# Expert jobs: the first half's sums scaled one loop body later, and two low rows copied back to back

## The chip, the cores and the metric

The kernel runs on one core of one Trainium2 chip. The metric is the device time of one execution in microseconds (us), given as the median of a few runs. The engines of the core have queues of their own: TensorE (PE) multiplies matrices, VectorE (DVE), ScalarE (ACT) and GpSimd (POOL) work on elements, and SyncE (SP) issues most of the DMA transfers. They wait for each other through semaphores: `then_inc` counts one up when an instruction is done, `wait_ge` holds an engine's queue until a count is reached.

## The reference

One layer of an encoder: two attention groups, an output projection, and then a mixture of experts, in which the change lies. Each of 1024 tokens goes to 4 of 32 experts, and each expert computes, for its tokens,

```
a = xb @ w_mlp1[e] + b_mlp1[e]
return _clamped_swiglu(a) @ w_mlp2[e] + b_mlp2[e]
...
ys = ys * slot_gate[:, None].astype(ys.dtype)
return jax.ops.segment_sum(ys, slot_tok, num_segments=T + 1)[:T]
```

with w_mlp1 of 1024 x 2048 and w_mlp2 of 1024 x 1024 for each expert, all in float32. The last lines matter here: every row of an expert's result is scaled by its gate and added to its token's row of the output.

## The kernel before

The attention stages end at about 855 us of the profiled execution. The rest is `experts`: a loop over jobs, here 32. A job is one expert with up to 256 of its tokens in two halves of 128 rows. A body of the loop has three forms, chosen by a number read from a table at its start: "one" (only the first half has tokens, 18 jobs here), "few" (the second half has at most 64, 13 jobs), "two" (1 job).

The weights of a job come in 12 pieces of 1 MB, piece k of 0 to 11; pieces 0 to 7 are w_mlp1, 8 to 11 w_mlp2. To multiply in float32 each piece is split in two: ScalarE rounds it (the conversion, `whi`, L1909) and VectorE subtracts the rounded from the whole (the subtraction, `wlo`, L2017). TensorE then makes three products for each block (L2191 to L2193), 12 of them for a piece and a half; in a "few" body the second half costs two products, because low and high parts of its rows share one operand (L2188, L2189), and its sums come out in two parts, in partitions 0 to 63 and 64 to 127, that have to be added.

The split of piece k + 3 is issued while TensorE is at piece k, and there are four buffers for each part. So the conversion of a body's piece 3 has to wait until TensorE is done with piece 11 of the body before. In what follows, "conversion 3" or "subtraction 4" is the one for that piece of a body; VectorE's last two subtractions in a body are those of the next body's pieces 1 and 2.

Between the pieces stand the steps of the SwiGLU: VectorE adds the bias (`sg`, L2039) and forms the hidden rows (`lin`, L2044 and L2029; `hh`, L2024), ScalarE applies the activation, and TensorE turns the hidden rows over, 128 x 128 at a time (L2181), at piece 5 and at piece 8. TensorE's products of pieces 8 to 11 gather the first half's result in `y_ps`, the second half's in the banks of `gl_ps`.

At the end of a body stands `finish`. For the first half it waits for TensorE's last product and scales `y_ps` by the gates into `ys` (two activations, L1953). In a "few" body it then copies the upper 64 rows of the second half's two banks to `low` (L1949), VectorE adds them to the lower 64 rows (`few_finish`, L2091) and scales (L2095). There is one `low` buffer, so the second copy waits until the first addition is done.

GpSimd gathers the rows of the next jobs (L1836), spreads the bias row over the partitions (L1880, the broadcast, which reads SBUF and writes SBUF), adds the finished halves to the output with indirect DMAs (L1884), and, when these have been stored, copies the next job's gates to `idc` (`keep`, L1842 and L1843; counted in `idx_kept`). The very first gates are copied before its loop, behind a broadcast that waits for the first bias row:

```
pool.wait_ge(b1_landed, 16)
pool.partition_broadcast(b1[:, :], b1[0:1, :], channels=P).then_inc(b1_spread, 1)
...
pool.wait_ge(rows1.last_stored, 16 * 2)
keep(idc, idn, idx_kept)
```

Of the kernel before, what the change touches and what calls it, by code (L numbers as in the profile page):

```python
# [22 lines left out]
ALU = mybir.AluOpType  # L23
# [3 lines left out]
P = 128  # L27
# [1670 lines left out]
def experts(nc, a, first, rows1, jobs, v_dram, slot_dram, sums):  # L1698
# [4 lines left out]
    with ExitStack() as ctx:  # L1703
# [14 lines left out]
        sg = sb("sg", [P, 2, 512])  # L1718
        lin = sb("lin", [P, 2, 512])
        low = sb("low_rows", [FEW, 512])  # L1720
        gf = sb("g_few", [FEW, 512])
        hh = sb("hh", [P, 2, 512])
        ys = sb("ys", [P, 2, D])
# [23 lines left out]
        t_ready, t_hi, t_lo = pair("t_ready"), pair("t_hi"), pair("t_lo")  # L1747
        x0_ready, x0_hi, x0_lo = sem("x0_turned"), sem("x0_hi"), sem("x0_lo")
        x1_ready, x1_hi, x1_lo = sem("x1_turned"), sem("x1_hi"), sem("x1_lo")
        low_in, gf_in = sem("low_rows_in"), sem("few_summed")  # L1750
        y_stored, x_landed = pair("y_stored"), rows1.x_landed
        idx_landed, idx_held, idx_kept = sem("idx_landed"), sem("idx_held"), sem("idx_kept")
        dve_chain = sem("dve_chain5")
# [75 lines left out]
        def _(pool):  # L1829
# [15 lines left out]
            pool.wait_ge(rows1.idx_first, 16)  # L1845
            for half in range(2):
                gather(half)
            for half in (1, 0):
                pool.memset(ys[:, half, :], 0.0).then_inc(y_out[half], 1)
            pool.wait_ge(b1_landed, 16)  # L1850
            pool.partition_broadcast(b1[:, :], b1[0:1, :], channels=P).then_inc(b1_spread, 1)
            for half in range(2):
                pool.wait_ge(x_landed[half], 16)
            pool.wait_ge(rows1.last_stored, 16 * 2)
            keep(idc, idn, idx_kept)
            pool.wait_ge(idx_kept, 2)
            load_idx(1)
            pool.wait_ge(idx_landed, 16)
            pool.wait_ge(x0_ready, 1)
# [2 lines left out]
            with pool.Fori(0, n) as j:  # L1862
                pool.wait_ge(x1_ready, j + 2)
                pool.sem_inc(passed, 1)
                gather(1)
                pool.wait_ge(idx_kept, j * 2 + 2)
                pool.sem_inc(passed, 1)
                keep(idm, idn, idx_held)
                for half in range(2):
                    pool.wait_ge(x_landed[half], j * 16 + 32)  # L1870
                pool.wait_ge(idx_held, j * 2 + 2)
                pool.sem_inc(passed, 1)
                load_idx(j + 2)
                pool.wait_ge(idx_landed, j * 16 + 32)
                pool.wait_ge(x0_ready, j + 2)
                pool.sem_inc(passed, 1)
                gather(0)
                pool.wait_ge(b1_landed, j * 16 + 32)
                pool.sem_inc(passed, 1)
                pool.partition_broadcast(b1[:, :], b1[0:1, :], channels=P).then_inc(b1_spread, 1)  # L1880
                for half in range(2):
                    pool.wait_ge(y_out[half], j + 2)
                    pool.sem_inc(passed, 1)
                    pool.indirect_dma_start(out=sums[:, :],  # L1884
                                            out_offset=bass.IndirectOffsetOnAxis(ap=idc[:, half, 0:1], axis=0),
                                            in_=ys[:, half, :], in_offset=None, bounds_check=SEQ - 1,
                                            oob_is_err=False, compute_op=ALU.add).then_inc(y_stored[half], 16)
                for half in range(2):
                    pool.wait_ge(y_stored[half], j * 16 + 16)
                pool.sem_inc(passed, 1)  # L1890
                keep(idc, idm, idx_kept)
# [5 lines left out]
        @block.scalar  # L1897
        def _(act):
            act.preload_act_table(ACT.Gelu_apprx_sigmoid)
            act.sem_inc(g_out[0], 1)  # L1900
            act.sem_inc(g_out[1], 1)
            act.sem_inc(t_hi[1], 1)
# [37 lines left out]
                else:  # L1940
                    act.copy(xt_hi[:, 1, :, :], t_ps[:, :, :].rearrange("p b (k m) -> p (b k) m", m=P)).then_inc(x1_hi, 1)

            def finish(j, half, kind):
                await_bank(act, j, NP - 1, half, kind)
                act.wait_ge(idx_kept, j * 2 + 2)
                if half and kind == "few":
                    for q in range(2):
                        act.wait_ge(gf_in, j * 6 + (5 + q))
                        act.copy(low[:, :], gl_ps[FEW:P, q, 1, :]).then_inc(low_in, 1)  # L1949
                    return  # L1950
                for q in range(2):
                    src = y_ps[:, q, :] if half == 0 else gl_ps[:, q, 1, :]
                    ins = act.activation(ys[:, half, 512 * q:512 * q + 512], src, ACT.Copy,  # L1953
                                         scale=idc[:, half, 1:2].bitcast(F32))
                ins.then_inc(y_out[half], 1)

            def body(j, kind):
                halves = (0,) if kind == "one" else (0, 1)
# [14 lines left out]
                for k in range(NP):  # L1973
                    if k == 10 and kind == "one":
                        keep_x0(j + 1)
                    split(j, k + AHEAD)
                    if k in (1, 5) and kind == "few":
                        low_glu(j, k // 4)
                    if k in (2, 6):
# [7 lines left out]
                    if k == 8:  # L1987
                        if kind != "one":
                            keep_x0(j + 1)
                        for half in halves:  # L1990
                            keep_h(j, 1, half, kind)
                for half in halves:
                    finish(j, half, kind)

            for k in range(AHEAD):
                split(0, k)
            keep_x0(0)
            act.sem_inc(low_in, 1)
            n = job_count(act)
            with act.Fori(0, n) as j:  # L2000
                turn(act, body, j)

        @block.vector
        def _(dve):
# [6 lines left out]
            dve.sem_inc(t_lo[1], 1)  # L2011
            dve.sem_inc(x1_lo, 1)
            dve.sem_inc(gf_in, 1)

            def split(j, k):
                dve.wait_ge(hi_done, j * NP + (k + 1))  # L2016
# [71 lines left out]
            def few_finish(j):  # L2088
                for q in range(2):
                    dve.wait_ge(low_in, j * 6 + (6 + q))  # L2090
                    dve.tensor_tensor(ys[0:FEW, 1, 512 * q:512 * q + 512], gl_ps[0:FEW, q, 1, :], low[:, :], ALU.add  # L2091
                                      ).then_inc(gf_in, 1)
                dve.wait_ge(gf_in, j * 6 + 7)
                dve.wait_ge(idx_kept, j * 2 + 2)
                dve.tensor_scalar(ys[0:FEW, 1, :], ys[0:FEW, 1, :], idc[0:FEW, 1, 1:2].bitcast(F32), None, ALU.mult  # L2095
                                  ).then_inc(y_out[1], 1)

# [265 lines left out]
```

## Time and the profile before

| | |
|---|---|
| median of 3 runs | 2379.11 us (2378.57 to 2379.63) |
| the profiled execution | 2378.17 us |
| its span, first to last instruction | 2376.4 us |
| TensorE busy | 2277.4 us (96%) |
| VectorE busy | 1880.0 us (79%) |
| ScalarE busy | 1397.1 us (59%) |
| GpSimd busy | 594.4 us (25%) |
| granted TensorE clock, mean | 0.979 of 2.4 GHz |

The shares are means over stages with different limits. The change touches only the last 1520 us, where TensorE is nearly always busy; what remains there to win is the short stretches in which it waits, and what can be lost is any new one. So the profile is read here by TensorE's waits in the expert loop, and then by the timelines of the engines it waited for.

### The profile page before, as it was taken

How to read it: one execution, taken by the hardware profiler on the slowest of the kernel's cores; microseconds unless marked ns; L12 is line 12 of the kernel's file. 1: busy time of each engine (PE TensorE's matmuls, PEld its weight loads, DVE VectorE, ACT ScalarE, POOL GpSimd, SP SyncE). 2: the span in 40 equal slices, each digit the busy share in tenths (PEclk: the TensorE clock that was granted, in tenths of full speed). 3: DMA queues.
4: the chain of work that ended last, by engine and by line, in shares of the span. 5: the costliest groups of instructions: out<-in, count | busy, mean ns of one | idle time of the engine just before them, and what ended most of it. 6: DMA issues, size and time to landing. Idle time of an engine off the chain costs nothing. (4 is left out here: it accounts for less than half of the span.)

```text
span 2376.4 us, 34973 instructions
## 1 busy us (share of the span) xinstructions
PE 2277.4 (96%) x10657; PEld 1712.1 (72%) x10658; DVE 1880.0 (79%) x2414; ACT 1397.1 (59%) x1675; POOL 594.4 (25%) x549
## 2 busy tenths in 40 slices
PE   7999999999999969999999999999999999999996
PEld 6778765555548857787777777777777777777775
DVE  4476555999977778798886689887879778989986
ACT  5233454888863446575764567565656556757755
POOL 0133000111111234232332115231223221424423
PEclk9999998999999969999999999999999999999998
DMA  5243822313114379798996779786879767979986
GB/s 165 72 122 99 183 45 87 72 37 72 36 31 131 56 264 348 250 347 290 316 333 217 223 262 367 247 310 232 292 260 316 239 234 264 363 250 364 375 292 224
DMA packets 250623, 516.02 MB, mean 217 GB/s; under 512 B 28513, under 2 KB 59873, under 8 KB 250513
## 3 DMA queue, kind: packets, MB, share of 16 engines
q1 hardware_dynamic: 229522, 480.54, 59.5%
q0 software_dynamic: 21024, 34.50, 6.2%
q8 instruction: 42, 0.69, 0.1%
q14 instruction: 35, 0.29, 0.0%
HBM read 493.59 MB, written 55.95 MB: 231 GB/s over the span
## 5 line engine op out<-in xcount | busy, mean ns | idle before, releaser
L2017 DVE TENSOR_TENSOR wlo<-raw_first,whi 128x2048 fp32r<-128x2048 f32 x259 | 619.3, 2409 | 110.3 <-ACT whi L1909 103.8
L1909 ACT CAST whi<-raw_first 128x2048 fp32r<-128x2048 f32 x259 | 489.4, 1907 | 141.1 <-PE gl_ps L2189 95.0
L2191 PE MATMUL gl_ps<-whi,xt_hi 128*128 128x512 f32 x1056 | 419.8, 398 | 14.4 <-DVE wlo L2017 7.3
L2193 PE MATMUL gl_ps<-whi,xt_lo 128*128 128x512 f32 x1056 | 413.5, 392 | 0.0
L2192 PE MATMUL gl_ps<-wlo,xt_hi 128*128 128x512 f32 x1056 | 413.0, 391 | 0.0
L2017 DVE TENSOR_TENSOR wlo<-raw_later,whi 128x2048 fp32r<-128x2048 f32 x128 | 292.2, 2283 | 64.6 <-ACT whi L1909 64.6
L1909 ACT CAST whi<-raw_later 128x2048 fp32r<-128x2048 f32 x128 | 240.8, 1908 | 69.3 <-PE gl_ps L2189 48.0
L2191 PEld LDWEIGHTS gl_ps<-whi,xt_hi 128*128 128x128 f32 x1056 | 199.4, 189 | 67.7 <-issue 10.2
L2193 PEld LDWEIGHTS gl_ps<-whi,xt_lo 128*128 128x128 f32 x1056 | 199.4, 189 | 43.1
L2192 PEld LDWEIGHTS gl_ps<-wlo,xt_hi 128*128 128x128 f32 x1056 | 199.7, 189 | 40.3
L1836 POOL DMA_INDIRECT xg<-v_dram,idn x67 | 124.7, 1861 | 411.6 <-PE t_ps L2161 347.8
L2191 PE MATMUL y_ps<-whi,ht_hi 128*128 128x512 f32 x512 | 206.4, 403 | 0.0
L2193 PE MATMUL y_ps<-whi,ht_lo 128*128 128x512 f32 x512 | 200.1, 391 | 0.0
L2192 PE MATMUL y_ps<-wlo,ht_hi 128*128 128x512 f32 x512 | 199.5, 390 | 0.0
L877 DVE CUSTOM_DVE_ANT_0 e<-s_ps,gain_mask_zero,meta_nm 128x1024 f32<-128x1024 f32 x128 | 163.4, 1277 | 11.5 <-DVE dsb L892 9.4
L2189 PE MATMUL gl_ps<-wlo,xt_hi 128*64 128x512 f32 x416 | 164.7, 396 | 0.0
L2188 PE MATMUL gl_ps<-whi,xt_hi 128*128 128x512 f32 x416 | 162.3, 390 | 0.0
L1884 POOL DMA_INDIRECT out_h<-ys,idc x64 | 128.8, 2013 | 121.6 <-ACT ys L1953 81.6
L801 ACT ACTIVATE e<-e,nm 128x1040 f32<-128x1040 f32 x128 | 149.1, 1165 | 10.1 <-DVE nm L877 9.0
L997 PE MATMUL o_ps<-pt,v_all 128*64 128x512 f32 (+1 forms) x288 | 138.9, 605 | 0.0
L1880 POOL PARTITION_BROADCAST b<-b x32 | 95.9, 2996 | 169.0 <-DMA b<-in_b_mlp 168.9
L2191 PEld LDWEIGHTS y_ps<-whi,ht_hi 128*128 128x128 f32 x512 | 96.2, 188 | 22.5 <-issue 2.6
(299 smaller groups left out, 4064.7 us busy)
## 6 DMA issues: line engine op xcount, KB each, us to landing
raw_first<-in_w_mlp SPq DMA_DIRECT2D x260, 1024.0 KB, 6.5
raw_later<-in_w_mlp SPq DMA_DIRECT2D x130, 1024.0 KB, 5.9
k_st<-qk_dram SPq DMA_DIRECT2D x32, 260.0 KB, 7.5
xs<-in_x SPq DMA_DIRECT2D x16, 512.0 KB, 5.3
w_in_raw<-in_w_in SPq DMA_DIRECT2D x32, 256.0 KB, 3.3
qk_dram<-qk_hi SPq DMA_DIRECT2D x24, 256.0 KB, 2.4
qk_dram<-qk_lo SPq DMA_DIRECT2D x24, 256.0 KB, 2.9
q_st<-qk_dram SPq DMA_DIRECT2D x16, 256.0 KB, 6.5
```

What stands on the lines that cost most here:

```text
L801: act.activation(e[:, n % 2, i, :], e[:, n % 2, i, :], ACT.Exp, bias=nm[:, k:k + 1], scale=-1.0, accum_out=total[:, n % 16, i:i + 1]).then ...
L877: dve.tensor_tensor_reduce(e[:, n % 2, i, 0:SEQ], S(i), zero[:, :], -1.0, meta_nm[:, (n // NT) % 2, at:at + 1], ALU.add, ALU.min, nm[:, k: ...
L997: ins = pe.matmul(o_ps[DV:P, :], vt, pt[0:r, g % 2, c, :], start=(c == 0), stop=(c == 8), skip_group_check=True)
L1836: pool.indirect_dma_start(out=xg[:, half, :], out_offset=None, in_=v_dram[:, :], in_offset=bass.IndirectOffsetOnAxis(ap=idn[:, half, 0:1], ...
L1884: pool.indirect_dma_start(out=sums[:, :], out_offset=bass.IndirectOffsetOnAxis(ap=idc[:, half, 0:1], axis=0), in_=ys[:, half, :], in_offse ...
L1909: act.copy(whi[:, k % SPL, :], raw(k)).then_inc(hi_done, 1)
L2017: dve.tensor_tensor(wlo[:, k % SPL, :], raw(k), whi[:, k % SPL, :].bitcast(F32), ALU.subtract).then_inc(lo_done, 1)
L2188: ins = pe.matmul(bank, xh[:, 1, kc, :], hi, start=start, stop=stop, skip_group_check=True)
L2189: ins = pe.matmul(bank[0:FEW], xh[:, 1, kc, 0:FEW], lo, start=False, stop=stop, skip_group_check=True)
L2191: pe.matmul(bank, xh[:, half, kc, :], hi, start=start, stop=False, skip_group_check=True)
L2192: pe.matmul(bank, xh[:, half, kc, :], lo, start=False, stop=False, skip_group_check=True)
L2193: return pe.matmul(bank, xl[:, half, kc, :], hi, start=False, stop=stop, skip_group_check=True)
```

## The change

A job's first half is no longer scaled at the end of its body but in the next body, behind conversion 3 (`finish_last`, called at k == 0). The first body has no job before it: there `y_ps` is cleared to zero by VectorE ahead of time, and zeros are scaled. For that ScalarE waits, once, ahead of its loop, until `y_ps` is cleared and until the first gates are in `idc` (`idx_kept` at 3; the counts of `idx_kept` move up by one everywhere). One call behind the loop scales the last job's first half. What stays at the end of a body is the second half's part (`finish_second`). In it the two copies of a "few" body go to two places of a new buffer (`low_y`), and the second no longer waits for VectorE's first addition.

```
-            for half in (1, 0):
-                pool.memset(ys[:, half, :], 0.0).then_inc(y_out[half], 1)
+            pool.memset(ys[:, 1, :], 0.0).then_inc(y_out[1], 1)
...
-            def finish(j, half, kind):
-                await_bank(act, j, NP - 1, half, kind)
-                act.wait_ge(idx_kept, j * 2 + 2)
-                if half and kind == "few":
-                    for q in range(2):
-                        act.wait_ge(gf_in, j * 6 + (5 + q))
-                        act.copy(low[:, :], gl_ps[FEW:P, q, 1, :]).then_inc(low_in, 1)
-                    return
+            def scaled(j, half):
                 for q in range(2):
                     src = y_ps[:, q, :] if half == 0 else gl_ps[:, q, 1, :]
                     ins = act.activation(ys[:, half, 512 * q:512 * q + 512], src, ACT.Copy,
                                          scale=idc[:, half, 1:2].bitcast(F32))
                 ins.then_inc(y_out[half], 1)
+
+            def finish_last(j):
+
+                act.wait_ge(w_used, j * NP + SPL)
+                act.sem_inc(passed, 1)
+                act.wait_ge(idx_kept, j * 2 + 1)
+                scaled(j, 0)
+
+            def finish_second(j, kind):
+                await_bank(act, j, NP - 1, 1, kind)
+                act.wait_ge(idx_kept, j * 2 + 3)
+                if kind == "few":
+                    act.wait_ge(gf_in, j * 6 + 5)
+                    for q in range(2):
+                        act.copy(low_y[:, q, :], gl_ps[FEW:P, q, 1, :]).then_inc(low_in, 1)
+                else:
+                    scaled(j, 1)
...
                     split(j, k + AHEAD)
+                    if k == 0:
+                        finish_last(j)
...
-                for half in halves:
-                    finish(j, half, kind)
+                if kind != "one":
+                    finish_second(j, kind)
...
             act.sem_inc(low_in, 1)
+            act.wait_ge(y_cleared, 1)
+            act.wait_ge(idx_kept, 3)
             n = job_count(act)
             with act.Fori(0, n) as j:
                 turn(act, body, j)
+            finish_last(n)
...
+            dve.memset(y_ps[:, :, :], 0.0).then_inc(y_cleared, 1)
```

ScalarE's queue from its last work ahead of the loop to the loop's start, before (the rows of `jobs` read the number of jobs and, in the loop, the form of the body):

```order
L1934 CAST xt_hi<-t_ps 128x1024 [waits x0_turned]
L1765 TENSOR_LOAD jobs
L1765 ISA x2
L2000 UNCONDITIONAL_BRANCH
L2000 ISA
```

The same place now:

```order
L1935 CAST xt_hi<-t_ps 128x1024 [waits x0_turned]
L1766 TENSOR_LOAD jobs [waits idx_kept,y_cleared]
L1766 ISA x2
L2015 UNCONDITIONAL_BRANCH
L2015 ISA
```

The read of the number of jobs, and with it all of ScalarE's loop, now waits for the first gates. The start of a "one" body on ScalarE, conversions 3 to 5, before (w_landed3_in to w_landed5 are the slots that the weights land in):

```order
L1908 ISA [waits w_landed3_in]
L1909 CAST whi<-raw_first 128x2048 [waits w_used]
L1908 REGISTER_ALU [waits w_landed4]
L1909 CAST whi<-raw_later 128x2048 [waits w_used]
L1908 REGISTER_ALU [waits w_landed5]
L1909 CAST whi<-raw_later 128x2048 [waits w_used]
```

And now, where the two scalings of the job before stand between conversions 3 and 4:

```order
L1909 ISA [waits w_landed3_in]
L1910 CAST whi<-raw_first 128x2048 [waits w_used]
L1947 ACTIVATE ys<-y_ps,idc 128x512 [waits w_used,idx_kept]
L1947 ACTIVATE ys<-y_ps,idc 128x512
L1909 REGISTER_ALU [waits w_landed4]
L1910 CAST whi<-raw_later 128x2048 [waits w_used]
```

The end of a "few" body on ScalarE, before:

```order
L1953 ACTIVATE ys<-y_ps,idc 128x512 [waits idx_kept,half0_ready]
L1953 ACTIVATE ys<-y_ps,idc 128x512
L1788 REGISTER_ALU
L1948 REGISTER_ALU [waits idx_kept,w_used]
L1949 COPY low_rows<-gl_ps 64x512 [waits few_summed]
L1948 REGISTER_ALU
L1949 COPY low_rows<-gl_ps 64x512 [waits few_summed]
```

And now, where the scalings are gone and the second copy waits for nothing of its own:

```order
L1789 REGISTER_ALU
L1962 REGISTER_ALU [waits idx_kept,w_used]
L1964 COPY low_sums<-gl_ps 64x512 [waits few_summed]
L1964 COPY low_sums<-gl_ps 64x512
L1774 UNCONDITIONAL_BRANCH
```

## Rows read from the trace of the kernel before

**Rows 1.** Waits of TensorE, 855 us to the end: total us, times, longest.

```profile
PE t_ps L2181 <- DVE hh L2024: 13.2, 16, 0.9
...
PE gl_ps L2191 <- DVE wlo L2017: 7.3, 9, 3.2
```

**Rows 2.** Busy us by stretch: length, PE, PEld, DVE, ACT, POOL; PEclk, DMA share, GB/s.

```profile
882.00:906.00 24.00, 21.75 (x104) 17.74 (x102) 23.93 (x17) 17.16 (x15) 7.39 (x5) 1.00 0.93 334
904.00:912.00 8.00, 5.05 (x12) 4.04 (x13) 5.67 (x3) 2.95 (x3) 7.27 (x2) 0.61 1.04 385
2193.30:2228.80 35.50, 34.70 (x161) 28.55 (x161) 34.33 (x24) 26.53 (x19) 17.23 (x10) 1.00 1.01 371
```

**Rows 3.** TensorE's timeline: first and last of seven such waits.

```profile
1066.01 0.66 PE L2181 MATMUL t_ps<-ident,hh 128*128 128x128 f32 x4 [0.77 <-DVE hh L2024]
...
2254.50 0.66 PE L2181 MATMUL t_ps<-ident,hh 128*128 128x128 f32 x4 [0.77 <-DVE hh L2024]
```

**Rows 4.** ScalarE's timeline where "one" follows "one": start, us, instruction, idle before.

```profile
2188.75 3.75 ACT L1909 CAST whi<-raw_first 128x2048 fp32r<-128x2048 f32 x2
2193.31 1.27 ACT L1953 ACTIVATE ys<-y_ps,idc 128x512 f32<-128x512 f32 x2 [0.81 <-PE y_ps L2193]
2195.29 1.91 ACT L1909 CAST whi<-raw_first 128x2048 fp32r<-128x2048 f32 x1 [0.71 <-ACTq L1970]
```

**Rows 5.** VectorE's timeline, same place.

```profile
2191.72 4.48 DVE L2017 TENSOR_TENSOR wlo<-raw_first,whi 128x2048 fp32r<-128x2048 f32 x2
2197.24 3.14 DVE L2017 TENSOR_TENSOR wlo<-raw_first,whi 128x2048 fp32r<-128x2048 f32 x1 [1.03 <-ACT whi L1909]
2200.30 2.28 DVE L2017 TENSOR_TENSOR wlo<-raw_later,whi 128x2048 fp32r<-128x2048 f32 x1
...
2207.09 6.68 DVE L2017 TENSOR_TENSOR wlo<-raw_first,whi 128x2048 fp32r<-128x2048 f32 x3
```

**Rows 6.** GpSimd's timeline: same place, a place before "few", and the last job.

```profile
2194.98 3.39 POOL L1880 PARTITION_BROADCAST b<-b  x1
...
1813.63 2.42 POOL L1880 PARTITION_BROADCAST b<-b  x1 [2.15 <-DMA b<-in_b_mlp]
...
2360.96 4.14 POOL L1880 PARTITION_BROADCAST b<-b  x1 [2.62 <-DMA b<-in_b_mlp]
```

**Rows 7.** VectorE's timeline at the second of these.

```profile
1811.61 6.45 DVE L2017 TENSOR_TENSOR wlo<-raw_first,whi 128x2048 fp32r<-128x2048 f32 x2
```

**Rows 8.** ScalarE's timeline where "one" follows "few".

```profile
1135.99 0.58 ACT L1949 COPY low_rows<-gl_ps 64x512 f32<-64x512 f32 x1 [0.75 <-DVE ys L2091]
1138.76 1.91 ACT L1909 CAST whi<-raw_first 128x2048 fp32r<-128x2048 f32 x1 [2.18 <-ACTq L1970]
```

**Rows 9.** VectorE's timeline, same place.

```profile
1140.77 2.29 DVE L2017 TENSOR_TENSOR wlo<-raw_first,whi 128x2048 fp32r<-128x2048 f32 x1 [2.69 <-ACT whi L1909]
1142.98 2.28 DVE L2017 TENSOR_TENSOR wlo<-raw_later,whi 128x2048 fp32r<-128x2048 f32 x1
```

**Rows 10.** TensorE's timeline, same place.

```profile
1143.20 0.47 PE L2191 MATMUL gl_ps<-whi,xt_hi 128*128 128x512 f32 x1 [0.49 <-DVE wlo L2017]
```

**Rows 11.** ScalarE's queue: its read of the number of jobs, ahead of the loop.

```profile
L1765 ACTq TENSOR_LOAD <-jobs x1: 484/484/484, 862.9 to 862.9; - x1
```

**Rows 12.** ScalarE's timeline: conversion 3 of the first body.

```profile
865.24 1.90 ACT L1909 CAST whi<-raw_first 128x2048 fp32r<-128x2048 f32 x1 [1.45 <-ACTq L1970]
```

**Rows 13.** GpSimd's timeline: the second copy of the first gates.

```profile
873.70 0.29 POOL L1843 COPY idc<-idn 128x2 f32<-128x2 f32 x1
```

**Rows 14.** VectorE's timeline: its first subtractions, and 6 to 8 of the first body.

```profile
858.69 6.70 DVE L2017 TENSOR_TENSOR wlo<-raw_first,whi 128x2048 fp32r<-128x2048 f32 x3 [4.00 <-ACT whi L1909]
...
882.01 6.68 DVE L2017 TENSOR_TENSOR wlo<-raw_first,whi 128x2048 fp32r<-128x2048 f32 x3
```

**Rows 15.** TensorE's timeline: first product of piece 3, and of the second body.

```profile
877.27 0.39 PE L2191 MATMUL gl_ps<-whi,xt_hi 128*128 128x512 f32 x1
...
906.95 0.79 PE L2191 MATMUL gl_ps<-whi,xt_hi 128*128 128x512 f32 x1 [3.21 <-DVE wlo L2017]
```

More of the change, by code:

```diff
@@ L1720, in experts @@
         low = sb("low_rows", [FEW, 512])
+        low_y = sb("low_sums", [FEW, 2, 512])
         gf = sb("g_few", [FEW, 512])
@@ L1749, in experts @@
         x1_ready, x1_hi, x1_lo = sem("x1_turned"), sem("x1_hi"), sem("x1_lo")
-        low_in, gf_in = sem("low_rows_in"), sem("few_summed")
+        low_in, gf_in, y_cleared = sem("low_rows_in"), sem("few_summed"), sem("y_cleared")
         y_stored, x_landed = pair("y_stored"), rows1.x_landed
@@ L1855, in _ @@
             keep(idc, idn, idx_kept)
-            pool.wait_ge(idx_kept, 2)
+            pool.wait_ge(idx_kept, 3)
             load_idx(1)
@@ L1865, in _ @@
                 gather(1)
-                pool.wait_ge(idx_kept, j * 2 + 2)
+                pool.wait_ge(idx_kept, j * 2 + 3)
                 pool.sem_inc(passed, 1)
@@ L1899, in _ @@
             act.preload_act_table(ACT.Gelu_apprx_sigmoid)
+            act.sem_inc(idx_kept, 1)
             act.sem_inc(g_out[0], 1)
@@ L2090, in few_finish @@
                     dve.wait_ge(low_in, j * 6 + (6 + q))
-                    dve.tensor_tensor(ys[0:FEW, 1, 512 * q:512 * q + 512], gl_ps[0:FEW, q, 1, :], low[:, :], ALU.add
+                    dve.tensor_tensor(ys[0:FEW, 1, 512 * q:512 * q + 512], gl_ps[0:FEW, q, 1, :], low_y[:, q, :], ALU.add
                                       ).then_inc(gf_in, 1)
                 dve.wait_ge(gf_in, j * 6 + 7)
-                dve.wait_ge(idx_kept, j * 2 + 2)
+                dve.wait_ge(idx_kept, j * 2 + 3)
                 dve.tensor_scalar(ys[0:FEW, 1, :], ys[0:FEW, 1, :], idc[0:FEW, 1, 1:2].bitcast(F32), None, ALU.mult
```

## The prediction

> **What bounds the kernel now.** I read the waits of TensorE first, for the stretch from 855 us on, since only the expert loop is changed and TensorE is nearly always busy there. The reader is to see how little is left: 16 waits for the hidden rows, 13.2 us in all, and 9 for a subtraction, 7.3 us [rows 1]. One of the nine, 3.21 us, stands at the first return to the loop's start [rows 15], where the change moves nothing of TensorE's; the other eight are some 0.5 us each, together 7.3 - 3.2 = 4.1 us. So the loop cannot give more than 13.2 + 4.1 = 17.3 us, however early ScalarE's conversion 3 comes.
>
> Then I asked, by timelines of the four engines, what makes TensorE late at those places. There are two cases.
>
> "One" behind "one", seven times, each with a wait of about 0.8 us for `hh` at piece 8 (the first and the last of the seven are shown) [rows 3]: 7 x 0.8 = 5.6 us. In one such body of 35.5 us TensorE is busy for 34.7 and VectorE for 34.33 [rows 2]. Where does VectorE lose the rest? It is idle for 1.03 us ahead of subtraction 3, by the view for ScalarE's conversion, and that subtraction then takes 3.14 us where its neighbour takes 2.28 [rows 5]. The conversion waits for TensorE's last product, then the scalings (1.27 us from 2193.31) and ScalarE's way around the loop; it runs from 2195.29 to 2197.20 [rows 4]. So far the scaling looks like the culprit. But GpSimd's broadcast was issued at 2194.98 and ended at 2198.37 [rows 6]. VectorE's pair of subtractions ended at 2196.20 [rows 5]: the broadcast got through only then. Subtraction 3, started at 2197.24, ended at 2200.38; less its usual 2.28 it ran from 2198.10. It waited for the broadcast, not for the conversion alone.
>
> "One" behind "few", nine times, with the other waits for `hh` (13.2 - 5.6 = 7.6 us) and the eight of about 0.5 us at piece 3 [rows 1, 10]. Here ScalarE is held up in the "few" body: the second copy waits 0.75 us for VectorE's addition, and conversion 3 starts at 1138.76 [rows 8]. Subtraction 3 starts at 1140.77 behind 2.69 us of idleness, subtraction 4 directly after it, at 1142.98 [rows 9].
>
> **The change, part by part.**
>
> *Scaling out of the end of "one" bodies.* Conversion 3 may start when TensorE's last product is done, at 2193.31 instead of 2195.29: ScalarE's queue goes around the loop under its last two conversions, which end at 2192.50 [rows 4]. It ends at 2195.22, and VectorE could begin at 2196.20, when its pair is done, 1.04 us sooner. What stands in the way is the broadcast, issued at 2194.98. One row shows what happens when VectorE is back to back and a broadcast is waiting: at 1813.63 a broadcast was issued shortly ahead of the seam of two subtractions; it took 2.42 us, so it got in at the seam, and the pair took 6.45 us instead of 4.48 [rows 6, 7]. The loss is 1.97 us. Applied here: subtraction 3 runs from about 2196.20 + 1.90 = 2198.10, as now. The gain is nothing, 7 x 0. Were subtraction 3 to go first, the broadcast would take the next seam, and subtraction 4 would start at 2196.20 + 2.2 + 1.97 = 2200.4, as now at 2200.30 [rows 5]. VectorE and broadcast together fill the body either way: 34.33 busy (0.86 of it the delay inside subtraction 3) + 1.03 idle. Bounds: 0 and 5.6 us gained.
>
> The Trainium skill (SBUF — State Buffer, "Who interferes with whom") says that VectorE and GpSimd contend for a shared pair of ports when VectorE reads two SBUF inputs and GpSimd reads SBUF, that the first to issue keeps it for the whole instruction, and that the other blocks fully. By that rule, too, the broadcast that waits at the seam or the subtraction that takes it only trade places, so the rule speaks against a gain here; the pair of 6.45 us agrees with it.
>
> *Scaling into the next "one" body, behind "few".* The back-to-back copies spare at most the 0.75 us. Conversion 3 then starts at 1138.76 - 0.73 = 1138.03. But behind it now stand the scalings: conversion 4 starts 1.84 (two conversions take 3.75, one 1.91) + 1.18 (the two scalings' 1.27 less 0.09 of overlap) later, at 1141.05, and ends at 1142.96 [rows 4, 8]. Subtraction 4 starts at 1143.0; before, it started at 1142.98 [rows 9]. The 0.73 us and VectorE's earlier subtraction 3 are given back between subtractions 3 and 4. TensorE's wait at piece 3 goes, but from subtraction 4 on VectorE has no gap until `hh`, so TensorE meets the same moments at pieces 6 and 8. Gain 0, between -0.1 and +0.1 for each of nine; if VectorE didn't bind, up to 7.6 + 4.1 = 11.7 us.
>
> *Scaling into "few" and "two" bodies.* TensorE needs almost twice as long for a piece there and waits for neither engine; the scalings lie in ScalarE's waits. Cost 0. GpSimd adds the first half to the output some us later; its broadcast and later gathers still come behind the same events of TensorE and VectorE. Cost 0; a late gather would show as a wait of TensorE for x.
>
> *The start.* Clearing `y_ps` lies in VectorE's 4.00 idle us ahead of its first subtraction [rows 14]; the nearest row of a pass of that kind, 2.28 us for four times 512 columns, is shorter than that. Dropping one clearing on GpSimd gives nothing, because it then waits for the bias row. What costs is ScalarE's new wait. The first gates are in `idc` at 873.70 + 0.29 = 873.99 [rows 13]. ScalarE's read of the number of jobs stood at 862.9, and conversion 3 of the first body started 865.24 - 862.9 = 2.3 us later [rows 11, 12]. Queued behind the wait is all of ScalarE's loop. Now: read at 874.0, conversion 3 at 876.3, scalings at 878.1, conversion 4 at 879.3 to 881.2, subtraction 4 from 881.2. From subtraction 4 to 6 VectorE needs 2207.09 - 2200.30 = 6.8 us [rows 5]: subtraction 6 at 888.0 instead of 882.01 [rows 14]. That is 6.0 us late, and from 882 to 906 VectorE is busy for 23.93 of 24 us [rows 2], so nothing is made up; TensorE stood within about 0.1 of VectorE at piece 8. First TensorE waits at piece 3: subtraction 3 ends at 876.3 + 1.9 + 2.3 = 880.5, the piece was due at 877.27 [rows 15], 3.2 us; the other 2.7 us fall at pieces 6 and 8. I take 5.9 us. Bounds: 3.2 (only the first wait stays) and 8.6.
>
> The upper bound comes from the clock. After its 3.21 us of idleness at 903.7 TensorE shows a granted clock of 0.61 in the next stretch [rows 2, 15]: products at 1.2 instead of 2.4 GHz for some 5 us, 2.7 us lost. A wait of 3.2 us at piece 3 may do the same. I take nothing for it, since VectorE is later than even the slowed pieces.
>
> The Trainium skill (TensorE: Matmul & The Clock Gate, "Why this matters for your kernels") warns of idle gaps between bursts because the clock falls back; by it the sum would be 8.6 us. The row at 904 agrees that it happens after such a gap; that it lies on the path here no row shows.
>
> *The end.* The last job's scaling comes out of the loop, with the queue already there when TensorE finishes; GpSimd is anyhow in a broadcast from 2360.96 to 2365.10 [rows 6]. Cost 0.
>
> **Sum.** 5.9 + 0 + 0 = +5.9 us on the profiled execution: 2378.17 + 5.9 = 2384.1. The median of the runs lies 0.94 us above that execution, so 2379.1 + 5.9 = 2385.0 us, slower by 0.25%. About 0.2% (4.8 us) is what a measurement of this kernel can tell from no change.
>
> **The rivals.**
>
> A. The broadcast doesn't hold VectorE up once there is no gap. For it: only one place shows it at a seam. Then "one" behind "one" gains 5.6 us: 2385.0 - 5.6 = 2379.4, no change.
>
> B. The other side: an early conversion 3 frees VectorE in both cases, and all 17.3 us of waits go: 2385.0 - 17.3 = 2367.7, faster. It decides if subtraction 4 behind "few" starts well before 1142.98 and subtraction 3 behind "one" before 2198.1. Against it: conversion 4 behind the scalings, and a VectorE without gaps.
>
> C. The start costs only its first wait, because VectorE makes up the rest: 2379.1 + 3.2 = 2382.3, within the bound. Against it: 23.93 of 24 us.
>
> D. TensorE's clock falls at the new wait and that lies on the path: 2379.1 + 8.6 = 2387.7, slower.
>
> **How the numbers follow.** My forecast 0.50, A 0.13, B 0.08, C 0.15, D 0.14 (GpSimd late with rows for the next jobs counted with it). Slower by over 0.2%: forecast and D, less a twentieth for a forecast that comes out under 4.8 us: 0.59. Within: A, C and that twentieth: 0.33. Faster: 0.08. The range leaves out B below and something beyond D above: 2379.0 to 2388.0. The forecast's own range is 2384 to 2386.
>
> **What would show it.** Right: ScalarE's conversion 3 of the first body at about 876, TensorE idle for some 3 us ahead of piece 3 and again at pieces 6 and 8, its second body about 5.9 us later; behind "one", subtraction 3 still ends some 4.2 us after the pair; the waits for `hh` still 16 or so. Wrong: waits for `hh` gone behind "one" (A), gone everywhere (B), or a second body less than 4 us late (C).

## The result, and the profile after

| | before | after |
|---|---|---|
| median of 18 runs of each | 2380.02 us (2378.32 to 2382.97) | 2385.62 us (2382.39 to 2388.11) |
| ratio | 1 | 1.002, 95% interval 1.0014 to 1.0027 |
| the profiled execution | 2378.17 us | 2386.11 us |
| its span | 2376.4 us | 2384.5 us |
| mean granted clock | 0.979 | 0.978 |

The change makes the kernel 5.6 us slower. The forecast was 2385.0.

TensorE's waits in the changed kernel, from 855 us on (total us, times, longest):

```profile
PE t_ps L2198 <- DVE hh L2041: 14.5, 17, 1.0
...
PE gl_ps L2208 <- DVE wlo L2034: 6.1, 2, 3.4
PE gl_ps L2208 <- DVE sg L2056: 4.3, 8, 0.6
```

Against [rows 1] nothing of the 17.3 us in the loop has gone. There is one wait for `hh` more, and the eight waits of some 0.5 us are there as before; they stand at piece 4 behind the bias addition (`sg`) instead of at piece 3. The second long wait for a subtraction is new. It stands in the first body; timeline of the changed kernel there:

```profile
876.80 0.29 POOL L1844 COPY idc<-idn 128x2 f32<-128x2 f32 x1
...
879.57 1.90 ACT L1910 CAST whi<-raw_first 128x2048 fp32r<-128x2048 f32 x1 [11.87 <-ACTq L1981]
881.38 1.26 ACT L1947 ACTIVATE ys<-y_ps,idc 128x512 f32<-128x512 f32 x2
882.53 3.70 ACT L1910 CAST whi<-raw_later 128x2048 fp32r<-128x2048 f32 x2
...
881.51 2.29 DVE L2034 TENSOR_TENSOR wlo<-raw_first,whi 128x2048 fp32r<-128x2048 f32 x1 [10.87 <-ACT whi L1910]
...
891.26 6.69 DVE L2034 TENSOR_TENSOR wlo<-raw_first,whi 128x2048 fp32r<-128x2048 f32 x3
...
870.77 0.79 PE L2208 MATMUL gl_ps<-whi,xt_hi 128*128 128x512 f32 x1 [4.12 <-DVE xt_lo L2093]
883.95 0.47 PE L2208 MATMUL gl_ps<-whi,xt_hi 128*128 128x512 f32 x1 [2.67 <-DVE wlo L2034]
884.25 0.39 PE L2209 MATMUL gl_ps<-wlo,xt_hi 128*128 128x512 f32 x1
...
887.09 0.63 PE L2209 MATMUL gl_ps<-wlo,xt_hi 128*128 128x512 f32 x1
...
903.19 0.66 PE L2198 MATMUL t_ps<-ident,hh 128*128 128x128 f32 x4 [0.56 <-DVE hh L2041]
916.37 0.79 PE L2208 MATMUL gl_ps<-whi,xt_hi 128*128 128x512 f32 x1 [3.42 <-DVE wlo L2034]
```

The rows answer to [rows 12 to 15]. The gates are there at 877.09 (876.80 + 0.29); 2.5 us later ScalarE converts, behind 11.87 us of idleness. TensorE waits 2.67 us for that subtraction at piece 3, and 0.56 at piece 8. From its first product to the second body's it takes 45.60 us. Before it took 906.95 - 866.65 = 40.30, so the second body is **5.3 us** late in this pair of traces. The waits make up 3.4 of it: 2.67 + 0.56, and 0.2 more than the 3.21 us at the loop's return [rows 15]. Busy us by stretch show the rest (length, PE, PEld, DVE, ACT, POOL; PEclk, DMA share, GB/s), first of the kernel before, then of the changed one:

```profile
866.65:906.95 40.30, 37.10 (x160) 30.28 (x161) 33.68 (x23) 26.71 (x20) 14.06 (x11) 0.92 0.93 339
```

```profile
883.95:892.00 8.05, 8.05 (x28) 6.48 (x29) 7.47 (x7) 6.89 (x6) 5.46 (x4) 0.79 0.82 301
...
870.77:916.37 45.60, 38.96 (x160) 31.04 (x161) 34.06 (x24) 29.45 (x22) 17.42 (x11) 0.91 0.82 300
```

For the same 160 products TensorE is busy 1.9 us longer. Behind the wait of 2.67 us the granted clock is 0.79 over 8 us: the products that start from 885.41 to 888.37 take some 0.63 us each, at 1.2 GHz, their neighbours 0.39, at 2.4.

One pair of traces says this only roughly, because the first body's length varies. In the three traces of this document in which the gates hold ScalarE up ahead of its loop (changed kernel, wait alone, changed kernel without broadcasts) it takes 45.6 to 47.7 us, in the other eleven 40.2 to 41.8; the means lie 5.8 us apart. For the first three bodies together the means lie 6.1 us apart (144.6 and 138.5 us), where this pair gives 3.85. These kernels differ in other ways too, so this is a rough check.

The two profiled executions differ ahead of that too: TensorE's first product stands at 866.65 before and at 870.77 after, behind stages in which no instruction is changed. All comparisons of traces below are therefore made from that first product on. From there to the loop's last product the changed kernel takes 1496.40 us, the one before 1492.98: 3.4 more. What lies behind it takes 0.5 more (17.3 against 16.8).

Where "one" follows "few" (changed kernel, ScalarE, VectorE, TensorE):

```profile
1142.92 1.07 ACT L1964 COPY low_sums<-gl_ps 64x512 f32<-64x512 f32 x2 [2.73 <-PE gl_ps L2206]
1146.27 1.91 ACT L1910 CAST whi<-raw_first 128x2048 fp32r<-128x2048 f32 x1 [2.29 <-ACTq L1981]
1148.20 1.27 ACT L1947 ACTIVATE ys<-y_ps,idc 128x512 f32<-128x512 f32 x2
...
1148.21 2.29 DVE L2034 TENSOR_TENSOR wlo<-raw_first,whi 128x2048 fp32r<-128x2048 f32 x1 [2.62 <-ACT whi L1910]
1151.31 2.29 DVE L2034 TENSOR_TENSOR wlo<-raw_later,whi 128x2048 fp32r<-128x2048 f32 x1 [0.80 <-ACT whi L1910]
...
1154.26 0.50 PE L2208 MATMUL gl_ps<-whi,xt_hi 128*128 128x512 f32 x1 [0.54 <-DVE sg L2056]
```

The copies stand back to back, and the 0.75 us of [rows 8] are gone. But VectorE now sits idle for 0.80 us ahead of subtraction 4, which came directly behind subtraction 3 in [rows 9]: the two scalings hold up its conversion. Measured from the body's first product (1134.39 before, 1142.64 after), subtraction 4 starts 8.59 us in before, and 8.67 after.

Where "one" follows "one" (changed kernel, VectorE and GpSimd):

```profile
2199.03 6.68 DVE L2034 TENSOR_TENSOR wlo<-raw_first,whi 128x2048 fp32r<-128x2048 f32 x3
2205.63 4.25 DVE L2034 TENSOR_TENSOR wlo<-raw_later,whi 128x2048 fp32r<-128x2048 f32 x1
...
2203.58 4.29 POOL L1880 PARTITION_BROADCAST b<-b  x1 [1.34 <-DMA b<-in_b_mlp]
```

The idle 1.03 us of [rows 5] are gone: subtraction 3 is the third of an unbroken row. The broadcast then gets in behind it, and subtraction 4 takes 4.25 us instead of 2.28.

### The profile page after: what moved, and what is told of

It is laid out like the page before. It is cut to its first block and busy times, and to the rows that moved or that the text cites. A ratio compares the mean times of both kernels' runs of the same rounds, so it can differ in the third digit from the quotient of the medians.

```text
span 2384.5 us, 34981 instructions
## 1 busy us (share of the span) xinstructions
PE 2280.8 (96%) x10657; PEld 1715.7 (72%) x10658; DVE 1887.1 (79%) x2415; ACT 1394.3 (58%) x1677; POOL 584.6 (25%) x548
## 5 line engine op out<-in xcount | busy, mean ns | idle before, releaser
L2034 DVE TENSOR_TENSOR wlo<-raw_later,whi 128x2048 fp32r<-128x2048 f32 x128 | 302.1, 2360 | 65.0 <-ACT whi L1910 65.0
L1884 POOL DMA_INDIRECT out_h<-ys,idc x64 | 140.3, 2193 | 209.1 <-ACT ys L1947 195.7
L1837 POOL DMA_INDIRECT xg<-v_dram,idn x67 | 101.5, 1515 | 287.7 <-PE t_ps L2178 173.6
```

What stands on the lines that cost most here:

```text
L1837: pool.indirect_dma_start(out=xg[:, half, :], out_offset=None, in_=v_dram[:, :], in_offset=bass.IndirectOffsetOnAxis(ap=idn[:, half, 0:1], ...
L1884: pool.indirect_dma_start(out=sums[:, :], out_offset=bass.IndirectOffsetOnAxis(ap=idc[:, half, 0:1], axis=0), in_=ys[:, half, :], in_offse ...
L2034: dve.tensor_tensor(wlo[:, k % SPL, :], raw(k), whi[:, k % SPL, :].bitcast(F32), ALU.subtract).then_inc(lo_done, 1)
```

## The experiments

All are timed in five rounds beside the kernel before. To see where a time comes from I cut the loop, in each trace, at TensorE's first product behind each body with two halves ("few" or "two"). A cut of some 95.8 us holds a "one" behind a "few" and the next "few"; one of 131.3 us holds one more body, "one" behind "one". Means of three cuts of each kind (a fourth of the second kind, the first in the loop, stands behind a late return and is left out), and from the first product to the last, in us:

```
kernel                              "one"+"few"  "one"+"one"+"few"  difference  first to last
before                                    95.75             131.33       35.58        1492.98
after                                     95.73             131.37       35.64        1496.40
gates early                               95.73             131.36       35.63        1492.39
wait alone                                95.80             131.27       35.47        1500.73
copies alone                              94.91             130.46       35.55        1486.06
scalings alone, gates early               96.49             132.08       35.59        1499.53
behind conversion 5, gates early          95.08             132.26       37.18        1492.63
after, no broadcast                       95.76             130.24       34.48        1495.19
conversion 5, no broadcast                95.06             129.51       34.45        1482.96
before, no broadcast                      95.79             130.38       34.59        1490.14
behind conversion 4, gates early          95.08             130.73       35.65        1492.31
copies alone, no broadcast                94.95             129.62       34.67        1481.57
conversion 5, broadcast first             95.07             131.08       36.01        1488.25
copies alone, broadcast first             94.92             130.66       35.74        1485.45
```

The last column also holds what these cuts leave out. In the four kernels without the broadcast and in the one behind conversion 4, TensorE's first return from a "few" to a "one" body waits 3.2 to 3.4 us for its own queue, where the others wait 1.5 to 2.0. In all of these five but "after, no broadcast" the body behind it then runs at a granted clock of 0.95 and takes 36.2 to 36.3 us. Why is open.

Theory T is the prediction's or, in the later runs, what the runs before had suggested; U is the rival named in each expectation.

**The start: gates early, and the wait alone.** The changed kernel with the first gates copied as soon as the gathers are issued, and the kernel before with only the wait:

```
             for half in range(2):
                 gather(half)
+            keep(idc, idn, idx_kept)
...
             pool.wait_ge(rows1.last_stored, 16 * 2)
-            keep(idc, idn, idx_kept)
```

```
             act.sem_inc(low_in, 1)
+            act.wait_ge(idx_kept, 2)
             n = job_count(act)
```

> The changed kernel, with the first gates copied to idc right behind the first two gathers instead of behind the first broadcast, so that ScalarE's new wait ahead of the loop is met before ScalarE comes to it. Theory T (the forecast: the loss is that wait, the loop gains and loses next to nothing): the wait of TensorE at piece 3 of the first body goes, the second body's first product is 5.3 us earlier against the start of the loop than in the changed kernel, and the time is 0 to 2 us below the kernel before (ratio 0.999 to 1.000). Rival U (the loss lies in the loop, in the scalings between conversions 3 and 4 and in what they delay, and the start's wait is made up for later): still 4 to 6 us above the kernel before (ratio 1.002).

> The kernel before, with only a wait of ScalarE for the first gates ahead of its loop. T: 5 to 6 us above the kernel before (ratio 1.0021 to 1.0025), with a wait of TensorE of about 3 us at piece 3 of the first body and the second body's first product 5 to 6 us late. U: 0 to 1 us.

Early gates: 2379.18 us, 0.9999 (0.999 to 1.0008). The whole loss goes, so it was the wait, and nothing else in the change costs anything on balance. The second body comes 4.1 us sooner than in the changed kernel, where T had 5.3: the first body takes 41.51 us, within what it takes in the kernels that are not held up. The wait alone: 2387.57 us, 1.0032 (1.002 to 1.0044). TensorE in its first body:

```profile
883.32 0.76 PE L2192 MATMUL gl_ps<-whi,xt_hi 128*128 128x512 f32 x1 [4.18 <-DVE wlo L2018]
...
915.51 0.79 PE L2192 MATMUL gl_ps<-whi,xt_hi 128*128 128x512 f32 x1 [3.94 <-PEq L2236]
```

The second body is 6.6 us late, with 4.18 us of idleness at piece 3. T was right in sign and too small by 2 us. In this trace the gates come 19.1 us behind ScalarE's table load, its first work of this stage; in the changed kernel it was 17.5, in the third kernel that is held up so ("after, no broadcast") 18.2. So the longer wait need not be a difference of the two kernels.

**The two edits apart.** The kernel before with only the copies changed, and the kernel with early gates with only the scalings moved:

```
                 if half and kind == "few":
+                    act.wait_ge(gf_in, j * 6 + 5)
                     for q in range(2):
-                        act.wait_ge(gf_in, j * 6 + (5 + q))
-                        act.copy(low[:, :], gl_ps[FEW:P, q, 1, :]).then_inc(low_in, 1)
+                        act.copy(low_y[:, q, :], gl_ps[FEW:P, q, 1, :]).then_inc(low_in, 1)
```

```
                 if kind == "few":
-                    act.wait_ge(gf_in, j * 6 + 5)
                     for q in range(2):
-                        act.copy(low_y[:, q, :], gl_ps[FEW:P, q, 1, :]).then_inc(low_in, 1)
+                        act.wait_ge(gf_in, j * 6 + (5 + q))
+                        act.copy(low[:, :], gl_ps[FEW:P, q, 1, :]).then_inc(low_in, 1)
```

> The kernel before, with only the second part of the change: the two low copies of a few body go to two places of a buffer, back to back. T: behind few, conversion 3 starts about 0.73 us earlier, and with no scaling behind it conversion 4 and subtraction 4 do too; nine bodies gain 0.7 us each, 6 us below the kernel before (ratio 0.9975). U, or VectorE bound by something else in these bodies: 0 to 1 us gained.

> The first part of the change alone, with the first gates copied early as in the run above, and one low buffer as before. T: behind few, conversion 3 starts as before, the scalings push conversion 4 and subtraction 4 back by 0.7 us (1.18 less 0.5 of slack), nine bodies lose 0.7 us each: about 6 us above the kernel before (ratio 1.0026). A theory by which the scalings lie in time that ScalarE has to spare: 0, ratio 1.000, or a gain of up to 5.6 us from bodies behind one.

Copies alone: 2371.47 us, 0.9965 (0.9952 to 0.9979), faster than both kernels. Scalings alone: 2387.39 us, 1.0033 (1.0021 to 1.0045). ScalarE and VectorE at the same "few" to "one" place, first with the copies alone:

```profile
1137.57 1.91 ACT L1910 CAST whi<-raw_first 128x2048 fp32r<-128x2048 f32 x1 [2.29 <-ACTq L1971]
...
1139.51 2.29 DVE L2018 TENSOR_TENSOR wlo<-raw_first,whi 128x2048 fp32r<-128x2048 f32 x1 [2.62 <-ACT whi L1910]
1141.72 2.28 DVE L2018 TENSOR_TENSOR wlo<-raw_later,whi 128x2048 fp32r<-128x2048 f32 x1
```

and with the scalings alone:

```profile
1138.38 0.58 ACT L1964 COPY low_rows<-gl_ps 64x512 f32<-64x512 f32 x1 [0.75 <-DVE ys L2108]
...
1143.09 2.29 DVE L2034 TENSOR_TENSOR wlo<-raw_first,whi 128x2048 fp32r<-128x2048 f32 x1 [2.62 <-ACT whi L1910]
1146.17 2.29 DVE L2034 TENSOR_TENSOR wlo<-raw_later,whi 128x2048 fp32r<-128x2048 f32 x1 [0.80 <-ACT whi L1910]
```

From the first product (1133.94 and 1136.78) to subtraction 4 it is 7.78 us with the copies, 9.39 with the scalings, and was 8.59 before: -0.81 and +0.80. The cuts say the same (-0.84 and +0.74), and nine such places make 7.6 and 6.7 us; the runs gave -8.4 and +7.5. The 0.80 us of idleness are in the second fence and not in the first. Shown, then: the change is two edits of opposite sign and like size, and a start.

**The scalings further back.** Early gates, and `finish_last` behind conversion 5, then behind conversion 4:

```
                     split(j, k + AHEAD)
-                    if k == 0:
+                    if k == 2:
                         finish_last(j)
```

> The changed kernel with the gates copied early, and the first-half scalings behind conversion 5 of the next body instead of behind conversion 3. T (behind "few" the two scalings give back what the copies spare, because subtraction 4 hangs on conversion 4): subtraction 4 comes 7.8 us behind the job's first product, as with the copies alone, instead of 8.67; nine times 0.8 us are gained against the early gates, some 2372 us, 0.9968 of before, and TensorE waits for hidden rows about 0.8 us less often or shorter behind "few" only. Rival U (the scalings cost the same 1.2 us wherever they stand ahead of conversion 8, because VectorE has no gap there): 2379, 0.9999.

> As the run with the scalings behind conversion 5, but behind conversion 4. There subtraction 4 came early behind "few" (segments with one such place are 0.7 us shorter), but VectorE waited four times some 3.5 us for the bias row, because the later scalings put off GpSimd's chain (output, gates, gather, broadcast). T (that chain is the loss): subtraction 4 again some 7.8 us behind the job's first product, and fewer than four waits of VectorE for the bias row; about 2374, 0.9975 of before. Rival U (any scaling behind conversion 3 loses as much as it gains): 2381, 1.0003.

Behind conversion 5: 2381.50 us, 1.0003 (0.9994 to 1.0012). Behind conversion 4 (k == 1): 2382.23 us, 1.0002 (0.9993 to 1.0011). T missed both times. Its local claim held: "one"+"few" takes 95.08 in both, 0.65 us less. But behind conversion 5 "one" behind "one" takes 37.18 us instead of 35.6, and there T had nothing. GpSimd and VectorE in that kernel:

```profile
1047.51 5.00 POOL L1837 DMA_INDIRECT xg<-v_dram,idn  x1 [5.43 <-DMA idn<-slot_dram]
1052.54 2.30 POOL L1880 PARTITION_BROADCAST b<-b  x1
...
1042.69 6.69 DVE L2034 TENSOR_TENSOR wlo<-raw_first,whi 128x2048 fp32r<-128x2048 f32 x3
1049.29 2.29 DVE L2034 TENSOR_TENSOR wlo<-raw_later,whi 128x2048 fp32r<-128x2048 f32 x1
1055.04 0.69 DVE L2056 TENSOR_TENSOR sg<-gl_ps,b 128x512 f32<-128x512 f32 x1 [3.46 <-POOL b L1880]
```

The same two with early gates:

```profile
1040.72 2.50 POOL L1837 DMA_INDIRECT xg<-v_dram,idn  x1 [5.23 <-DMA idn<-slot_dram]
...
1040.01 6.68 DVE L2034 TENSOR_TENSOR wlo<-raw_first,whi 128x2048 fp32r<-128x2048 f32 x3
```

VectorE waits 3.46 us for the bias row. The broadcast stands behind a gather on GpSimd's queue, and that gather takes 5.00 us where the same one with early gates took 2.50. It starts 4.8 us into VectorE's unbroken row of subtractions (from 1042.69), with early gates 0.7 us into it (1040.72 and 1040.01). It is late because each step of GpSimd's queue waits for the one ahead: output behind the scalings, gates behind the output, indices of the next rows, gather, broadcast. VectorE has four such waits in the loop, 13.8 us in all. Behind conversion 4 there are two of them, 6.9 us; each of the two bodies takes 37.2 us instead of 35.6. VectorE's two waits and TensorE's first return from "few" to "one":

```profile
1054.92 0.69 DVE L2056 TENSOR_TENSOR sg<-gl_ps,b 128x512 f32<-128x512 f32 x1 [3.46 <-POOL b L1880]
...
2168.53 0.69 DVE L2056 TENSOR_TENSOR sg<-gl_ps,b 128x512 f32<-128x512 f32 x1 [3.45 <-POOL b L1880]
...
1007.71 0.50 PE L2208 MATMUL gl_ps<-whi,xt_hi 128*128 128x512 f32 x1 [3.36 <-PEq L2252]
```

So the bias row takes 3.2 us of the 5.9 that nine shorter "one"+"few" places give. The long return, with the slower body behind it, takes about as much again, and whether the later scalings have a part in that is not shown.

**GpSimd's queue in another order.** The broadcast ahead of the gather, in the kernel with the scalings behind conversion 5, and in the one with the copies alone:

```
+                pool.wait_ge(b1_landed, j * 16 + 32)
+                pool.sem_inc(passed, 1)
+                pool.partition_broadcast(b1[:, :], b1[0:1, :], channels=P).then_inc(b1_spread, 1)
                 pool.wait_ge(x0_ready, j + 2)
                 pool.sem_inc(passed, 1)
                 gather(0)
-                pool.wait_ge(b1_landed, j * 16 + 32)
-                pool.sem_inc(passed, 1)
-                pool.partition_broadcast(b1[:, :], b1[0:1, :], channels=P).then_inc(b1_spread, 1)
```

> The run with the scalings behind conversion 5, with GpSimd's broadcast ahead of its gather for the next job's first half. T (the bias row came late behind the slow gather): the four waits of VectorE for it go, the one-behind-one places take 35.6 us again, 2373, 0.997 of before. Rival U (the broadcast is late itself, or a late gather makes TensorE wait for x): 2380 or more, 1.000.

> The kernel before with the back-to-back copies alone, and GpSimd's broadcast ahead of its gather. T: VectorE does not wait for the bias row there, so the order of the two changes nothing: 2371.5, 0.9965 of before, as with the copies alone. Rival U (the broadcast falls into another place of VectorE's work): up to 5.6 us either way behind "one", 0.994 or 0.999.

Scalings behind conversion 5: 2381.49 us, 1.0004 (0.9995 to 1.0013), where T wanted 2373. The loop does come out shorter in its trace, 1488.25 us instead of 1492.63, though VectorE's waits for the bias row are now five of 2.4 us, 11.8 in all: the broadcast itself then falls into the unbroken row. The runs show none of these 4.4 us. Some 1.2 are lost again behind the last product (19.2 us against 18.1 in the kernel with the scalings behind conversion 5); the rest is about what the intervals, 2 us either way for each of the two kernels, leave open, and the profiled executions stood 1.7 us below the median here and 2.3 above it there. Copies alone: 2374.54 us, 0.9975 (0.9964 to 0.9985), no gain over 0.9965, as T had it; the two intervals overlap.

**No broadcast in the loop.** One line, `partition_broadcast` replaced by an increment of its semaphore, in four kernels. They leave out the spreading of every later bias row, so that all jobs add the first job's:

```
-                pool.partition_broadcast(b1[:, :], b1[0:1, :], channels=P).then_inc(b1_spread, 1)
+                pool.sem_inc(b1_spread, 1)
```

> The changed kernel without the loop's bias broadcasts; all jobs use the first job's bias row, so that work is left out. T (behind "one" VectorE and the broadcast together fill the body, and the moved scalings could not help for that reason): the seven waits of about 0.8 us for hidden rows behind "one" go, 5.6 us less than the changed kernel, 2380, 1.0000 of before; behind "few" nothing changes. Rival U (VectorE's own work fills the body): the waits stay, 2385, 1.0021.

> The kernel before without the loop's bias broadcasts (first job's bias row throughout). T: the broadcast alone makes TensorE late behind "one"; without it subtraction 3 takes 2.28 us instead of 3.14 even though the scalings still stand ahead of conversion 3, and seven waits of 0.8 us go: 2374.4, 0.9976. Rival U (the scalings ahead of conversion 3 are the cause, the broadcast only stands there): the waits stay near 0.8 us, 2380, 1.0000.

> Both: scalings behind conversion 5 and early gates, and no bias broadcasts in the loop (first job's bias row throughout). T: the two gains add, 7.3 and 5.6 us: 2367, 0.9946. Rival U (only the copies count): 2372, 0.9968.

> The kernel before with the back-to-back copies alone, and without the loop's bias broadcasts (first job's bias row throughout, so that work is left out). T (the copies help behind "few", the broadcast hurts behind "one", at different places): the gains add, 8.4 and 4.6 us, 2367, 0.9945, with the scalings where they always stood. Rival U (once the broadcast is gone the scalings at the end of a body bind behind "one"): 2371.5, 0.9965.

After: 2380.84 us, 0.9999 (0.999 to 1.0008), as T had it, and of the 17 waits for `hh` seven are gone:

```profile
PE t_ps L2198 <- DVE hh L2041: 9.1, 10, 0.9
```

Its profiled execution, 2384.49, is the slowest of its eleven runs, so its time from first to last product says little. Before: 2375.84 us, 0.9978 (0.9969 to 0.9987). TensorE's waits in the kernel before without broadcasts, and VectorE where "one" follows "one":

```profile
PE t_ps L2181 <- DVE hh L2024: 7.3, 8, 0.9
...
PE gl_ps L2191 <- DVE wlo L2017: 4.3, 8, 0.6
```

```profile
2191.92 4.49 DVE L2017 TENSOR_TENSOR wlo<-raw_first,whi 128x2048 fp32r<-128x2048 f32 x2
2197.47 2.29 DVE L2017 TENSOR_TENSOR wlo<-raw_first,whi 128x2048 fp32r<-128x2048 f32 x1 [1.06 <-ACT whi L1909]
```

Of 16 waits for `hh` eight are left. VectorE still sits idle for 1.06 us behind the scalings, yet TensorE is no longer late: with the broadcast away subtraction 3 takes 2.29 us instead of 3.14, and that is enough. The scalings at the end of a body cost nothing there, before or after. "One" behind "one" takes 34.5 to 34.7 us in all four kernels without the broadcast, wherever the scalings stand.

Scalings behind conversion 5: 2371.04 us, 0.9959 (0.9945 to 0.9972), 10.5 us less than with the broadcast; T had 2367 and U 2372, and the interval leaves both. Copies alone: 2366.74 us, 0.9937 (0.9924 to 0.995). The gains of the copies and of the missing broadcast add, as T had it. So even with the broadcast gone nothing is gained by moving the scalings.

## Why the prediction was right

The size, the sign and the place were right: 5.6 us measured, 5.9 forecast, and taking away ScalarE's new wait takes away the loss. That the two agree to 0.3 us is partly luck, as the parts of the sum show.

*The start, +5.9.* The second body is 5.3 us late; counted from ScalarE's table load (855.46 before, 859.58 after) the gates stood 1.0 us sooner. VectorE follows them as the text had it: subtraction 6 starts 20.49 us behind the first product instead of 15.36, 5.1 us late where the text had 6.0. How the 5.3 us are shared was off. The prediction had waits only, 3.2 us at piece 3 and 2.7 at pieces 6 and 8. Waits are 2.67 and 0.56, and 1.9 us are slower products: the clock did fall behind the wait, as rival D has it. The Trainium skill (TensorE: Matmul & The Clock Gate, "Why this matters for your kernels") warns of idle gaps between bursts; here the gap ahead of the fall, 2.67 us, was shorter than those it names. But the slow products were not added to the rest as in D's 8.6 us. They fill the time in which TensorE would otherwise have waited for VectorE, which is why the text had taken nothing for them: TensorE still waits 0.56 us for `hh` at piece 8, and quicker products would have made that wait longer. The wait alone makes the same sum at a longer gap: 4.18 at piece 3, 0.7 more at the loop's return, 1.7 in slower products (38.79 us for 160), 6.6 in all. Of the 5.3 us 3.4 are left at the loop's last product. A part comes back in the next two bodies (the cut that holds the first three is 3.85 us longer), which may be a draw of this pair, since over all traces the means of this cut lie 6.1 us apart. And 0.9 comes back in the body with two full halves, 68.91 us instead of 69.82, which is as short with the copies alone. The 3.4 us are near rival C's 3.2; but C's ground, a VectorE that makes up the rest, is not what the first body shows, and the runs' 5.6 us, with an interval from 3.3 to 6.4, stand above it.

*"Few" to "one", 0.* Right for the reason given: 8.67 us instead of 8.59 to subtraction 4. The copies' 0.81 us and the scalings' 0.80 cancel, as worked out from the 0.73 and the 1.18. The text's limit of 0.75 us for the copies was a little low: back to back the two take 1.07 us together, and 0.58 each when apart.

*"One" to "one", 0.* The size was right (35.64 us and 35.58), the main sub-step not. The text took it that the broadcast gets in at the seam ahead of subtraction 3; subtraction 3 went first, and the broadcast took the seam behind it, which the text gave as the other way to the same sum. The bound of 5.6 us (rival A) fell because the broadcast does hold VectorE up without a gap. The Trainium skill (SBUF — State Buffer, "Who interferes with whom") has VectorE, reading two SBUF inputs, and GpSimd, reading SBUF, exclude each other for a whole instruction; the 4.25 us of subtraction 4, and the 2.29 us of subtraction 3 without a broadcast, agree.

*GpSimd's later output, 0.* Right for this change, wrong as a rule. With the scalings two conversions later a longer delay made VectorE wait four times for the bias row. The step asked after late rows of x; what comes late first is the bias row, behind a slowed gather.

*The end, 0.* It costs half a us: the last scaling starts 1.27 us behind TensorE's last product, and started 0.81 us behind it before. ScalarE, first of the changed kernel, then of the one before:

```profile
2368.06 1.27 ACT L1947 ACTIVATE ys<-y_ps,idc 128x512 f32<-128x512 f32 x2 [1.27 <-PE y_ps L2210]
```

```profile
2360.06 1.27 ACT L1953 ACTIVATE ys<-y_ps,idc 128x512 f32<-128x512 f32 x2 [0.81 <-PE y_ps L2193]
```

*Not settled.* In this pair of traces loop and end make 3.9 us, the runs 5.6. The difference is no more than single traces vary by: the first body alone by 1.6 us among the eleven that are not held up, and the first product stands between 866.5 and 872.0 us over all kernels, behind stages in which no instruction is changed. One profiled execution of each cannot tell a draw from an effect.

## What to carry to other kernels

When an operation is moved to hide one wait, count what queues up behind its new place: here two scalings of 1.27 us gave back just what two copies had spared, and the half of the edit that moved less was worth 8.4 us by itself. A value that a moved step needs for its first round puts a wait ahead of the whole loop, and making that value a little earlier was worth all of the loss. A gap that one engine leaves may be the one through which another gets its work done, so before closing it look at who else uses it.

## What was not expected of the hardware

Which seam a waiting broadcast gets does not follow from who was there first. In the changed kernel (GpSimd, then VectorE):

```profile
913.66 6.58 POOL L1880 PARTITION_BROADCAST b<-b  x1 [2.40 <-DMA b<-in_b_mlp]
...
911.38 6.69 DVE L2034 TENSOR_TENSOR wlo<-raw_first,whi 128x2048 fp32r<-128x2048 f32 x3
```

and at the same place with early gates:

```profile
907.26 3.65 POOL L1880 PARTITION_BROADCAST b<-b  x1 [3.12 <-DMA b<-in_b_mlp]
...
904.27 8.65 DVE L2034 TENSOR_TENSOR wlo<-raw_first,whi 128x2048 fp32r<-128x2048 f32 x3
```

In the first the broadcast was issued 2.28 us into three subtractions, passed over at the seam ahead of the third, and ran only when VectorE paused: 6.58 us, and no delay of VectorE. In the second it was issued 2.99 us in, got the seam, and cost VectorE 1.97 us. It is not settled what decides. The 0.71 us between the two issues is the only difference that these rows show.

An indirect gather on GpSimd seems to be held up in the same way: 5.00 us well into VectorE's unbroken row of subtractions, and 2.50 early in one. The first ended at 1052.51, 0.9 us after that row (1051.58). That it waited for the row's end fits, but no run was made to show it, and no step of the prediction had reckoned with it.
